# Attention: whole weighting between two queries, softmax of a pair overlapped

## The edit

TensorE takes steps n and n + 1 in one pass of its loop: the whole weighting of an earlier tile, then for each of the two steps two score chunks, one chunk of transposes, the third score chunk and the two other chunks of transposes. Transposes and weighted sums alternate between banks 6 and 7 (`MID_BANK`) where each had a bank of its own. ScalarE now copies out the first transposes of n - 1 before the exponential of n, and the other two chunks after it; VectorE takes the maxima of n and n + 1 before it scales n. At the edge of a group the scores of step 1 and the value projections change places, and query projections are spread between the last transposes. Not shown below: the first output projections use banks 1, 2, 4 and 5, and VectorE's folding of the query weights is spread over three passes.

```diff
--- before.py
+++ after.py
@@ -340,6 +340,9 @@
                 eng.wait_ge(ada_mm, (JOBS[n][1] + 1) * KD)
             else:
                 eng.wait_ge(job_mm, sum(j[0] != "ada" for j in JOBS[:n + 1]))
+        def pv_at(t):
+            return bank[MID_BANK[("weigh", t)]][:, 0:P]
         block = ctx.enter_context(nc.Block())
@@ -641,9 +644,11 @@
                 mm.then_inc(proj_mm, 1)
             def values(i, g):
-                pe.wait_ge(q_out, i * 6 + (4, 6, 6)[g])
+                if g == 0 and not (isinstance(i, int) and i == 0):
+                    pe.wait_ge(t_out, i * 50)
+                    pe.wait_ge(pv_out, i * NT)
                 if g == 2:
-                    pe.wait_ge(k_out, i * 3 + 3)
+                    pe.wait_ge(v_out, i * 3 + 1)
                 for a in range(V_TILES[g]):
                     kt = 4 * g + a
                     for k in range(2):
@@ -656,8 +661,8 @@
                 t, j = divmod(n, 2)
                 if n == 0:
                     pe.wait_ge(k_out, i * 3 + ch + 1)
-                if n == 1 and ch < 2:
-                    pe.wait_ge(v_out, i * 3 + 2 + ch)
+                if n == 1 and ch == 0:
+                    pe.wait_ge(q_out, i * 6 + 6)
                 if n >= 2 and ch == 0:
                     pe.wait_ge(exp_ok, i * 18 + n - 1)
                 if t < NT - 1:
@@ -678,73 +683,85 @@
                         mm = pe.matmul(bank[Q_BANK[g]][:, 0:kn], wkv[:, k, 0, :], ckvT[:, k, k0:k0 + kn],
                                        start=(k == 0), stop=(k == 1))
                     mm.then_inc(proj_mm, 1)
-                values(i, 0)
                 pe.wait_ge(q_out, i * 6 + 5)
                 for ch in range(3):
                     score(i, 0, ch)
+                values(i, 0)
                 values(i, 1)
+                for ch in range(3):
+                    score(i, 1, ch)
                 values(i, 2)
             def attend(i, fill):
+                def bank_free(user):
+                    at = MID_ORDER.index(user)
+                    if at < 2:
+                        pe.wait_ge(v_out, i * 3 + 2 + at)
+                    elif MID_ORDER[at - 2][0] == "turn":
+                        pe.wait_ge(t_out, i * 50 + turns_before(*MID_ORDER[at - 2][1:]) + 1)
+                    else:
+                        pe.wait_ge(pv_out, i * NT + MID_ORDER[at - 2][1] + 1)
                 def turn(n, ch):
                     if ch == 0:
                         pe.wait_ge(norm_ok, i * 18 + n + 1)
-                    if (n, ch) != (0, 0):
-                        pe.wait_ge(t_out, i * 50 + turns_before(n, ch))
+                    bank_free(("turn", n, ch))
                     for a in range(CHUNK_TILES[ch] if n < 16 else 1):
                         kt = 4 * ch + a
-                        mm = pe.transpose(bank[6][:, a * P:(a + 1) * P], prob[n % 2][:, kt * P:(kt + 1) * P], ident)
+                        mm = pe.transpose(bank[MID_BANK[("turn", n, ch)]][:, a * P:(a + 1) * P],
+                                          prob[n % 2][:, kt * P:(kt + 1) * P], ident)
                     mm.then_inc(t_mm, 1)
-                def weigh(t, half):
-                    if t < NT - 1:
-                        pe.wait_ge(t_out, i * 50 + turns_before(2 * t + 1, 1 + half) + 1)
-                        tiles = range(5 * half, 5 * half + 5)
-                    else:
-                        pe.wait_ge(t_out, i * 50 + 50)
-                        tiles = range(10, 11)
-                    if t > 0 and half == 0:
-                        pe.wait_ge(pv_out, i * NT + t)
-                    for kt in tiles:
+                def weigh(t):
+                    pe.wait_ge(t_out, i * 50 + turns_before(2 * t + 1, 1 if t < NT - 1 else 0) + 1)
+                    bank_free(("weigh", t))
+                    for kt in range(10) if t < NT - 1 else range(10, 11):
+                        if kt == 8:
+                            pe.wait_ge(t_out, i * 50 + turns_before(2 * t + 1, 2) + 1)
                         for j in range(2):
                             src = kt if t < NT - 1 else 0
-                            mm = pe.matmul(bank[7][64 * j:64 * j + 64, 0:P], v_sb[:, kt, 64 * j:64 * j + 64],
+                            mm = pe.matmul(pv_at(t)[64 * j:64 * j + 64, :], v_sb[:, kt, 64 * j:64 * j + 64],
                                            probT[:, 2 * (t % 2) + j, src * P:(src + 1) * P],
                                            start=(kt in (0, 10)), stop=(kt in (9, 10)))
-                    if kt >= 9:
-                        mm.then_inc(pv_mm, 1)
-                for n in range(1, 16):
+                    mm.then_inc(pv_mm, 1)
+                for n in range(2, 16, 2):
+                    if n >= 4:
+                        weigh((n - 4) // 2)
                     score(i, n, 0)
-                    if n >= 2:
-                        turn(n - 2, 0)
                     score(i, n, 1)
-                    if n >= 2:
-                        turn(n - 2, 1)
-                    if n >= 4:
-                        weigh((n - 4) // 2, n % 2)
+                    turn(n - 2, 0)
                     score(i, n, 2)
-                    if n >= 2:
-                        turn(n - 2, 2)
-                for n in (16, 17):
-                    score(i, n, 0)
-                    turn(n - 2, 0)
-                    weigh(6, n % 2)
                     turn(n - 2, 1)
-                    fill(n - 16)
                     turn(n - 2, 2)
-                for n in (16, 17):
-                    turn(n, 0)
-                    weigh(7, n % 2)
-                    fill(n - 14)
-                weigh(8, 0)
+                    score(i, n + 1, 0)
+                    score(i, n + 1, 1)
+                    turn(n - 1, 0)
+                    score(i, n + 1, 2)
+                    turn(n - 1, 1)
+                    turn(n - 1, 2)
+                weigh(6)
+                score(i, 16, 0)
+                fill(0)
+                turn(14, 0)
+                turn(14, 1)
+                score(i, 17, 0)
+                fill(1)
+                turn(14, 2)
+                turn(15, 0)
+                fill(2)
+                turn(15, 1)
+                turn(15, 2)
+                fill(3)
+                turn(16, 0)
+                turn(17, 0)
+                weigh(7)
                 fill(4)
+                weigh(8)
...
@@ -1065,14 +1083,11 @@
                     t, j = divmod(n, 2)
                     act.wait_ge(t_mm, i * 50 + turns_before(n, ch) + 1)
                     w = CHUNK_TILES[ch] * P if n < 16 else P
-                    act.activation(probT[:, 2 * (t % 2) + j, ch * 512:ch * 512 + w], bank[6][:, 0:w],
+                    act.activation(probT[:, 2 * (t % 2) + j, ch * 512:ch * 512 + w], bank[MID_BANK[("turn", n, ch)]][:, 0:w],
                                    ACT.Copy).then_inc(t_out, 1)
-                for n in range(18):
-                    if n >= 2:
-                        turned(n - 2, 2)
-                    if 1 <= n <= 16:
-                        turned(n - 1, 0)
+                def exponential(n):
                     act.wait_ge(neg_ok, i * 18 + n + 1)
                     if n >= 2:
@@ -1082,9 +1097,19 @@
                     src = ps[:, s:s + 3, :].rearrange("p b f -> p (b f)")[:, 0:w]
                     act.activation(prob[n % 2][:, 0:w], src, ACT.Exp, bias=a_neg[:, n % 4:n % 4 + 1], scale=SCALE,
                                    accum_out=a_sum[:, n % 4:n % 4 + 1]).then_inc(exp_ok, 1)
-                    if 1 <= n <= 16:
+                for n in range(0, 18, 2):
+                    if n >= 2:
+                        turned(n - 2, 2)
+                        turned(n - 1, 0)
+                    exponential(n)
+                    if n >= 2:
                         turned(n - 1, 1)
-                turned(16, 0)
+                        turned(n - 1, 2)
+                    exponential(n + 1)
+                    turned(n, 0)
+                    if n < 16:
+                        turned(n, 1)
                 turned(17, 0)
             keys_out(0)
...
@@ -1377,37 +1403,55 @@
             def keys_values(i):
+                highest(i, 0)
                 values_out(i, 0)
-                highest(i, 0)
                 values_out(i, 1)
-                values_out(i, 2)
             def attend(i, more):
                 def weighed(t):
                     dve.wait_ge(pv_mm, i * NT + t + 1)
-                    dve.tensor_copy(mreg[:, bass.ds(i * T + 4 * T + t * P, P)], bank[7][:, 0:P]).then_inc(pv_out, 1)
-                for n in range(18):
+                    dve.tensor_copy(mreg[:, bass.ds(i * T + 4 * T + t * P, P)], pv_at(t)).then_inc(pv_out, 1)
+                def scaled(n):
                     w = KEYS if n < 16 else NPR
                     r = n % 4
-                    if n > 0:
-                        highest(i, n)
-                    if n % 2 and n >= 5:
-                        weighed((n - 5) // 2)
```

(51 more changed lines are left out.)

## The computation

```python
def attention(q, k, v):                       # Q_BLOCK = 128 queries
    ...
    def block(qi):
        s = jnp.einsum('bqhd,bkhd->bhqk', qi, k).astype(jnp.float32) * ATTN_SCALE
        pr = jax.nn.softmax(s, axis=-1).astype(v.dtype)
        return jnp.einsum('bhqk,bkhd->bqhd', pr, v)
...
def mla_keys_values(ckv, krope, w_kvb_l):
    kv = jnp.einsum('bmr,rf->bmf', ckv, w_kvb_l).reshape(b, m, C_HEADS, QK_NOPE + V_DIM)
    k_nope, v = kv[..., :QK_NOPE], kv[..., QK_NOPE:]
```

## Baseline

| | |
|---|---|
| time, median of 3 runs | 1698.72 us (1697.43 to 1701.19) |
| profiled execution | 1697.33 us, its span 1695.4 us |
| TensorE matmul (PE) busy | 1595.9 us, 94% |
| TensorE weight load (PEld) busy | 1255.0 us, 74% |
| VectorE (DVE) busy | 521.4 us, 31% |
| ScalarE (ACT) busy | 434.0 us, 26% |
| score matmuls (line 667) | 174.2 us in 400 instructions, 305.7 to 698.4 us |
| idle time of PE before transposes (line 698), ended by ScalarE | 8.6 us in 17 waits |

### Profiler output for the unedited kernel

One profiled execution on the slowest core, in us unless ns is written; L12 is line 12 of the kernel. 1 busy time (PEld: TensorE's weight loads), 2 busy tenths in 40 slices (PEclk: granted clock), 3 DMA queues, 4 the chain that ended last, 5 costly groups with the idle time before them and its releaser, 6 DMA issues.

```text
span 1695.4 us, 26723 instructions
## 1 busy us (share of the span) xinstructions
PE 1595.9 (94%) x10877; PEld 1255.0 (74%) x10877; DVE 521.4 (31%) x1184; ACT 434.0 (26%) x1010; POOL 110.5 (7%) x112
## 2 busy tenths in 40 slices
PE   4899998999999999999839999999999999999997
PEld 2745544665656656544429999999999999999996
DVE  3101433463645545214781111111111111111114
ACT  4200101553535535243421111111111111111114
POOL 0004300000000000021100000000000000000010
PEclk9999999999999999999959999999999999999998
DMA  7861004000000000053137787877778788777865
GB/s 308 307 268 37 0 0 149 14 1 14 0 0 13 0 2 1 1 211 112 69 126 252 273 280 267 310 262 274 267 275 311 263 289 286 262 275 276 287 223 236
DMA packets 113651, 288.31 MB, mean 170 GB/s; under 512 B 10112, under 2 KB 15143, under 8 KB 110399
## 3 DMA queue, kind: packets, MB, share of 16 engines
q1 hardware_dynamic: 108846, 270.27, 43.5%
q0 software_dynamic: 4752, 17.30, 3.9%
HBM read 265.39 MB, written 21.64 MB: 169 GB/s over the span
## 4 chain that ended last, share of the span: by engine, by line
PE 61%; issue 31%; DVE 3%; DMA 3%; POOL 1%; ACT 1%; SPq 1%; POOLq 0%; DVEq 0%; ACTq 0%
PE ps L925 30%; PE ps L943 15%; PE ps L494 8%; PE ps L556 2%; DMA wreg<-in_x_sample_dram 1%; POOL wreg L1720 1%; PE ps L507 1%; PE ps L587 1%; PE ps L900 1%; PE ps L908 1%; DVE list_idx L1491 1%; PE ps L547 1%; DMA mreg<-in_x_prompt_dram 1%; PE ps L576 1%; DVE creg L1490 1%
## 5 line engine op out<-in xcount | busy, mean ns | idle before, releaser
L925 PE MATMUL ps<-mreg,wreg 128*128 128x144 f32 x4096 | 516.9, 286 | 0.0
L925 PEld LDWEIGHTS ps<-mreg,wreg 128*128 128x128 f32 x4096 | 509.4, 190 | 0.2 <-issue 0.2
L943 PE MATMUL ps<-mreg,wreg 128*128 128x144 f32 x2048 | 265.3, 286 | 0.0
L943 PEld LDWEIGHTS ps<-mreg,wreg 128*128 128x128 f32 x2048 | 257.8, 190 | 0.0
L1632 DVE TENSOR_TENSOR mreg<-ps,mreg 128x144 f32<-128x144 f32 x128 | 39.4, 307 | 474.1 <-PE ps L925 474.1
L667 PE MATMUL ps<-wreg 128*128 128x512 f32 (+2 forms) x400 | 174.2, 525 | 0.0
L1165 ACT ACTIVATE mreg<-ps 128x144 f32<-128x144 f32 x128 | 37.1, 290 | 442.1 <-PE ps L925 442.1
L1068 ACT ACTIVATE hreg<-ps 128x512 f32<-128x512 f32 (+2 forms) x200 | 103.2, 516 | 167.6 <-PE ps L698 167.2
L698 PEld LDWEIGHTS ps<-const,hreg 128*128 128x128 f32 x648 | 76.6, 141 | 92.3 <-ACT hreg L1068 67.4
L494 PE MATMUL ps<-hreg,wreg 128*128 128x512 f32 (+1 forms) x432 | 143.2, 489 | 0.0
L767 PE MATMUL ps<-wreg,mreg 128*128 128x512 f32 x288 | 128.5, 597 | 1.2 <-DVE wreg L1428 1.2
(11 more groups left out here) (210 smaller groups left out, 1167.2 us busy)
## 6 DMA issues: line engine op xcount, KB each, us to landing
wreg<-in_w_e_dram SPq DMA_DIRECT2D x96, 2048.0 KB, 12.0
wreg<-in_w_ada_dram SPq DMA_DIRECT2D x24, 1024.0 KB, 10.1
out_dram<-wreg SPq DMA_DIRECT2D x9, 512.0 KB, 2.6
mreg<-in_x_sample_dram SPq DMA_DIRECT2D x8, 512.0 KB, 8.2
wreg<-in_w_out_dram SPq DMA_DIRECT2D x1, 4096.0 KB, 13.8
wreg<-in_x_sample_dram SPq DMA_DIRECT2D x8, 512.0 KB, 6.7
x_rows<-wreg SPq DMA_DIRECT2D x8, 512.0 KB, 2.9
xn_rows<-wreg SPq DMA_DIRECT2D x8, 512.0 KB, 2.6
```

What stands on the lines that cost most here:

```text
L925: mm = pe.matmul(o[:, 0:CAP], w[s][:, k, (f % 4) * P:(f % 4 + 1) * P], xsT[b][:, k, :], start=(k == 0), stop=(k == KD - 1))
L943: mm = pe.matmul(bank[4 + dm % 2][:, 0:CAP], w2[f // 4][:, f % 4, dm * P:(dm + 1) * P], hidT[:, f, :], start=(f == 0), stop=(f == 7))
```

## A guess before measuring

TensorE was taken as the limit in the attention. 1,699 us before, plus 30 for the pairs, minus 18 at the edges, rounded with the lighter first pair, gave 1,709 us, range 1,694 to 1,722.

## Measured

Slower: a run takes 0.82% more time than it did.

The changed kernel took 1,712.09 us (median of 4 runs, 1,711.07 to 1,714.14) against 1,698.08 us before (1,696.46 to 1,701.19). The ratio is 1.0082, with a 95% interval of 1.0064 to 1.0099: slower by 14.0 us, 3 us beyond the forecast of 1,709 and inside its range. The profiled span grew from 1,695.4 to 1,709.1 us.

What follows compares the result with a forecast made beforehand.

Steps and rivals of the forecast that it cites:

- The chain of ScalarE: In the attention: first copy, exponential, second copy take 3.08 us from first transposes to weighting; TensorE idles about 1.5 us.
- The pair: Two attention steps: 7.47 us plus 3.08, so 10.55 against 9.46; 28 times 1.1, some 30 us more.
- The edges: At group edges, moved scores and queries fill TensorE's waits: about 4 to 5 us back a group, 18 in all.
- the lighter first pair: First pair of steps in a group: taken as lighter when rounding the sum to 1,709 us; no size of its own.
- the saving of one weighting fewer: On TensorE in the attention: half as many weightings remove about 0.3 us of gaps for each pair of steps.
- the new wait: TensorE before the weighting: it needs the second chunk's copy, queued behind ScalarE's exponential; about 1.5 us idle.
- the way to a faster kernel: ScalarE's chain leaves TensorE under 1 us idle a pair, edges filled: about 1,686 us; faster by over 0.2% given 0.13.

## Review

### Why the prediction was right

**Main cause, shown.** The change puts the weighting of a tile directly behind the transposes that feed it, and ScalarE runs an exponential between the copies of their first and second chunks. TensorE idles 1.45 us before each such weighting: 28 waits, 40.6 us. With the exponential moved in front of the copies the wait shrank to 0.35 us and the kernel took 1,686.1 us instead of 1,712.1; with it moved behind them, 1,684.5 us. Either move turns 14 us of loss into 12 to 14 us of gain, so without this placement the changed kernel would be the faster one. The placement alone isn't new: the kernel before has an exponential between the same two copies as well, but its waits for them are 9.8 us in all. New is that the weighting needs the second copy at once, with no other work of TensorE left in front of it: with two score chunks put between, the waits of the weightings fell to 6.6 us. The Trainium skill ("TensorE: Matmul & The Clock Gate", section "Architectural detail: the array is 16× 32×32, not 1× 128×128") says that ScalarE and VectorE take their queue strictly first in, first out. The trace agrees: the transposes of both chunks left were done by 448.15 us, and their copies still began at 448.86, right behind the exponential.

**The chain of ScalarE.** Forecast from rows of the kernel before: 3.08 us from the first transposes to the weighting, about 1.5 us of it idle. Measured: 3.18 and 1.45.

**The pair.** Forecast for a pair of steps: 7.47 us from the start of the weighting to the first transposes of that chain, 10.55 in all. Measured: 7.43 and 10.60, which is 1.14 us more than the 9.46 us of before. The forecast took seven such pairs in each of four groups, some 30 us. The first pair of a group isn't one of them. It has no weighting of its own, and the kernel before waited 0.71 us there twice for a copy, which the second bank ends: it took 8.44 us before and 8.28 changed. So 24 pairs cost 27.4 us and the 4 first ones saved 0.6.

**The edges.** Forecast: 4 to 5 us given back a group, 18 in all. Each of the three first groups went from 103.0 to 106.1 us, and the last, up to its fifth output projection, from 119.5 to 122.9 us: 12.7 us longer together. Against the 26.8 us of the pairs, 14.1 us came back at the edges, about 3.5 a group, less than forecast. This is a difference, and no row shows it by itself. Another 1.0 us lies ahead of the attention (the first key projections start at 300.17 us instead of 299.19), which makes the 13.7 us of the spans. That last microsecond was not forecast. The other kernels tried, with the same program up to there, started them between 298.6 and 300.5 us, so it looks like scatter between runs.

**The sum.** The forecast's terms make 1,699 + 30 - 18 = 1,711 us; it took 2 us off for the lighter first pair without a row for them, and that pair was worth 5.2 us (four times 1.14, and the 0.6 saved). The edges were put 4 us too high, the first pair 3 us too low. These two errors nearly cancel: the mechanism and the cost of a pair were right, but that the total came within 3 us is in part luck.

**What was incomplete.** The forecast counted the saving of one weighting fewer, about 0.3 us a pair, and saw the new wait, but did not say that the half weightings also did a job: each covered the copy that stands behind the exponential. Gathering them alone, with all else as before, made the kernel 12.7 us slower (1,711.0 us). The forecast also named as the way to a faster kernel that the chain leaves less than 1 us idle, with 1,686 us: with the exponential moved and 0.35 us idle the kernel did take 1,686.1 us. That figure didn't follow from the condition, though: with 1.0 us idle instead of 1.45 in 28 pairs the kernel would still be at about 1,700 us, an estimate from these rows.

**What lies behind the first wait.** A pair of the changed kernel less its 1.45 us of idle time is about 9.2 us, but removing the wait didn't give that pair. Moving the weighting behind two score chunks gave 11 us of the 35 us that covering every such wait would give, since the scores then waited 0.87 us for the exponential; with the exponential in front of the copies as well the kernel stayed at 1,686.4 us, since by its trace VectorE's maximum came too late. No kernel tried ran at TensorE's pace alone; the best pair took 9.51 us. The kernels with the exponential moved gain on the kernel before although their pair, 9.69 us, is still longer than 9.46; their gain comes from the first pair and the edges of the groups: a group takes 99.7 us instead of 103.0. How much of it the two banks and how much the moved projections bring was not tried apart. Nor was the exponential moved in the kernel before; its waits for ScalarE's copies leave at most some 10 us for that.

### What to carry to other kernels

When producer and consumer of a small copy are put next to each other on the limiting engine, follow that copy through the in-order queue of the engine that makes it: what stands in front of it there becomes idle time, however little that engine is busy. Count what a piece of work covers before moving it; two halves may cost a few tenths more than one whole and still pay for themselves. And when one wait is removed, look for the next one within a microsecond behind it: here three waits, for a copy, an exponential and a maximum, lay that close.

### What the runs showed of the hardware

Weight loads stop for 0.17 us where TensorE goes from the weighting, whose tiles are 64 columns wide, to work of full width. From transposes to scores they don't. The loads of transposes and the scores behind them in the changed kernel, then those of a weighting and the first ones behind it:

```profile
443.80 0.83 PEld L714 LDWEIGHTS ps<-const,hreg 128*128 128x128 f32 x6
...
444.60 0.30 PEld L672 LDWEIGHTS ps<-wreg 128*128 128x128 f32 x2
...
449.56 2.19 PEld L727 LDWEIGHTS ps<-hreg,wreg 128*64 128x64 f32 x40 [1.66 <-ACT hreg L1086]
...
451.93 0.30 PEld L672 LDWEIGHTS ps<-wreg 128*128 128x128 f32 x2 [0.17 <-issue]
```

The idle time of 1.45 us did not lower TensorE's clock: over the first group the granted clock was 1.00 (the column behind POOL), the higher level of 2.4 GHz, in the changed kernel as before.

```profile
300.20:406.30 106.10, 95.72 (x681) 65.62 (x680) 52.79 (x100) 49.64 (x93) 0.00 (x0) 1.00 0.02 6
```
